# One weight ring for three stages, adaLN columns in one run, earlier merge weights, and GpSimd's low parts in the gate stage of a hybrid decoder block

## The chip, the cores and the metric

The kernel runs on one core of a Trainium2 chip. The metric is the device time of one execution in microseconds, as the median of several. The core's engines work beside each other and meet at semaphores: TensorE (PE) multiplies matrices, VectorE (DVE), ScalarE (ACT) and GpSimd (POOL) work element by element, and SyncE (SP) issues loads and stores. They share one memory on the chip, SBUF; PE's results land in PSUM, in eight banks of 128 x 512 numbers.

## What is computed

One decoder block on 512 tokens of width 1024, in float32. A token mixer (a gated short convolution and a gated delta rule, merged by sigmoid gates) is followed by a product-key retrieval of 128 experts for each token. Each has a norm before and after it, and shift, scale and gate from a vector c:

```python
mod = jax.nn.silu(c) @ w_ada[l] + b_ada[l]
sh1, sc1, gt1, sh2, sc2, gt2 = jnp.split(mod[:, None, :], 6, axis=-1)
h = rmsnorm(x, norm_pre_mix[l]) * (1.0 + sc1) + sh1
...
merged = jax.nn.sigmoid(gate_sc) * br_sc + jax.nn.sigmoid(gate_dn) * br_dn
...
x = x + gt1 * rmsnorm(y, norm_post_mix[l])
h = rmsnorm(x, norm_pre_ffn[l]) * (1.0 + sc2) + sh2
...
u = jnp.take(u_tab, ib, axis=0)
act = jax.nn.gelu(jnp.einsum('btd,bted->bte', hb, u), approximate=False)
vv = jnp.take(v_tab, ib, axis=0)
return jnp.einsum('bte,bted->btd', gb * act, vv)
...
x = x + gt2 * rmsnorm(y, norm_post_ffn[l])
```

## The kernel before

The program is a row of stages, each a block at whose end all engines meet: project (0 to 180 us), delta (to 407), merge (to 616), retrieve (to 1041), the gate stage (scatter_stage in the code, to 1296) and the expert stage. Within a stage each engine has its own list of instructions, written out by hand, and semaphores with counts order them; there is no scheduler.

A float32 matmul is made of three: each operand is split into a high part (ACT copies it in a shorter format) and a low part (the rest, a subtraction), and PE multiplies high by high, high by low and low by high. A weight tile of 128 x 1024 thus passes a load by SP, a copy by ACT, a subtraction and 24 matmuls. The loads go to rings of tiles, whose slots come free when the subtraction is done.

**Project stage.** DVE makes the adaLN numbers: mod_column multiplies one row tile of w_ada (128 x 1024, in a ring of AR = 6 tiles) by silu(c), which lies in PSUM (bank_pair), and sums along the row. Sixteen columns, shift and scale, are needed for h; 32 more come later. ACT squares the four token tiles of x (its line 364), DVE makes 1/std (rstd, line 437) and x times rstd (xn, line 440), PE turns it (xT), and ACT applies shift and scale (h_raw, line 380) and makes the high part (h_hi, line 383). This goes in four pairs of h tiles: in each, DVE makes four columns, a few small operations up to scale (line 449), then the two low parts h_lo (line 452). PE multiplies each h tile by the small weights w_ab (line 307), then runs the projection's tiles (line 318). At tile 10 the norms of q and k are inverted (RECIPROCAL, line 503), and PE spreads them (line 337).

**Delta and merge stage.** The weight ring wring goes on in delta. The merge stage has its own ring of two tiles (merge_w), its own high and low parts, and loads them from its start. There PE first turns the gates into rows (matmuls with diag, line 996, which DVE makes, line 1104, in two halves), then runs four rounds of six products (line 1005): two gates (h times weights, products 0 and 1) and one branch (product 2), twice. DVE makes the branches' low parts (line 1108) and joins the branches (lines 1117 to 1124). Last PE mixes: eight weight tiles (line 1028) into eight sums y; the last two tiles are used together, sum by sum. ACT squares each y (line 1086), and DVE and ACT add it to x with its norm.

**Gate stage.** It makes a dense matrix of gates and, beside it, 36 tiles of the product of h and the expert table u, and dots of h with u rows that were fetched. A loop of six iterations (NR) has eight units each. In a unit, DVE makes two sets of one-hot matrices: hot1 (line 1588, one TENSOR_TENSOR of 128 x 1024) and hot2 (line 1592, eight TENSOR_SCALAR of 128 x 128, compare with an index and multiply by a gate); then, in units 0, 1, 2, 4, 5 and 6, u's low part (line 1597, 128 x 1024); then one dot (line 1601), which reads a fetched row and h_own, both in SBUF. PE multiplies hot1 by hot2 (line 1624) and runs the unit's u tile (line 1633). POOL only fetches rows (line 198), each after the dot four before it has read its slot:

```python
if n >= R:
    pool.wait_ge(row_used, n - R + 1)
pool.indirect_dma_start(own_rows[:, n % R], None, tables[n // NS],
```

## Time and profile before

| | |
|---|---|
| median of 3 runs | 1945.85 us (1945.83 to 1947.31) |
| profiled execution | 1948.68 us, span 1946.8 us |
| mean granted clock of PE | 0.965 of full speed |
| PE busy | 1786.5 us, 92% of the span |
| DVE, ACT, POOL busy | 1339.8, 701.2, 757.5 us |

The span runs from the first to the last instruction of the profiled execution; what lies around it is 1.9 us. Busy shares are means over stages with different limits, so each stage is read by itself: by its own stretch of an engine's timeline, where a gap is shown with what ended it, and by tables of busy time by stretch.

### The profile page before, as it was taken

The numbers are of one execution on the slowest core, as the hardware profiler recorded it, in microseconds if no ns is written. First come the engines' busy times: TensorE is split into PE (matmuls) and PEld (weight loads), VectorE is DVE, ScalarE is ACT, GpSimd is POOL, SyncE is SP. The second block draws the span as 40 slices with busy tenths as digits, with TensorE's granted clock in tenths as the row PEclk, the third lists the DMA queues.
The fourth block names the chain that finished last, engine by engine and source line by source line (L and its number), as shares of the span: only waits on it lengthen the run. The fifth ranks groups of instructions, "written<-read, shape, count | busy, mean of one in ns | idle before, by whom it ended". The sixth has DMA issues, their size and how long they took to land. (4 is left out here: it accounts for less than half of the span.)

```text
span 1946.8 us, 31281 instructions
## 1 busy us (share of the span) xinstructions
PE 1786.5 (92%) x11421; PEld 1570.5 (81%) x11421; DVE 1339.8 (69%) x2857; ACT 701.2 (36%) x1041; POOL 757.5 (39%) x443
## 2 busy tenths in 40 slices
PE   2899899979995998999998999979999999999997
PEld 1566777868874787999998999969998888888886
DVE  4783555543323467878776999967787888777776
ACT  3432223333314323333333445433333333333333
POOL 0332233214432345777772333313455443333330
PEclk9898999989997999999998999989999999999999
DMA  7672010013322226888885999998789999988983
GB/s 256 228 256 87 24 35 13 2 55 97 97 87 101 73 87 205 291 291 285 290 280 173 304 313 302 312 315 287 262 326 331 360 370 368 328 322 317 327 319 114
DMA packets 178681, 432.51 MB, mean 222 GB/s; under 512 B 15752, under 2 KB 91656, under 8 KB 178464
## 3 DMA queue, kind: packets, MB, share of 16 engines
q1 hardware_dynamic: 125088, 273.71, 42.1%
q0 software_dynamic: 36864, 134.23, 19.2%
q10 hardware_dynamic: 16640, 23.36, 3.3%
q8 instruction: 57, 0.93, 0.2%
q14 instruction: 32, 0.26, 0.0%
HBM read 383.54 MB, written 47.71 MB: 222 GB/s over the span
## 5 line engine op out<-in xcount | busy, mean ns | idle before, releaser
L198 POOL DMA_INDIRECT own_rows<-in_peer_v_dram,own_row x128 | 214.4, 1675 | 328.7 <-DVE y_own L1888 310.0
L1384 POOL TENSOR_TENSOR piece_lo<-v_tile,piece_hi 128x1024 fp32r<-128x1024 f32 x84 | 202.0, 2405 | 153.8 <-ACT piece_hi L1314 153.7
L198 POOL DMA_INDIRECT own_rows<-in_u_rows_dram,own_row x128 | 161.8, 1264 | 246.9 <-DVE own_rows L1601 185.4
L1245 PE MATMUL bank<-h_hi,piece_hi 128*128 128x384 f32 (+1 forms) x672 | 237.2, 353 | 13.8 <-DVE h_lo L1490 7.0
L1245 PE MATMUL bank<-h_lo,piece_hi 128*128 128x384 f32 (+1 forms) x672 | 234.9, 350 | 0.0
L1245 PE MATMUL bank<-h_hi,piece_lo 128*128 128x384 f32 (+1 forms) x672 | 234.9, 350 | 0.0
L1798 PE MATMUL bank<-v_hi,coef_lo 128*128 128x512 f32 x512 | 199.7, 390 | 0.0
L1798 PE MATMUL bank<-v_lo,coef_hi 128*128 128x512 f32 x512 | 199.6, 390 | 0.0
L1798 PE MATMUL bank<-v_hi,coef_hi 128*128 128x512 f32 x512 | 199.2, 389 | 0.1
L1314 ACT ACTIVATE piece_hi<-v_tile 128x1024 fp32r<-128x1024 f32 x84 | 89.3, 1063 | 254.2 <-PE bank L1245 244.9
L1873 DVE TENSOR_TENSOR v_lo<-v_tile,v_hi 128x1024 fp32r<-128x1024 f32 x128 | 156.5, 1223 | 24.7 <-ACT v_hi L1829 22.8
L1888 DVE SCALAR_TENSOR_TENSOR y_own<-own_rows,own_coef,y_own 128x1024 f32<-128x1024 f32 x128 | 163.8, 1280 | 1.3 <-DMA own_rows<-in_peer_v_dram,own_row 0.2
L1829 ACT ACTIVATE v_hi<-v_tile 128x1024 fp32r<-128x1024 f32 x128 | 135.0, 1055 | 48.2 <-PE bank_pair L1798 48.2
L1245 PEld LDWEIGHTS bank<-h_hi,piece_hi 128*128 128x128 f32 x672 | 127.6, 190 | 21.4 <-issue 10.7
L1833 ACT ACTIVATE coef_hi<-coef 128x384 fp32r<-128x384 f32 x128 | 67.1, 524 | 211.5 <-DVE coef L1912 211.5
L1245 PEld LDWEIGHTS bank<-h_hi,piece_lo 128*128 128x128 f32 x672 | 127.3, 189 | 6.0
L1245 PEld LDWEIGHTS bank<-h_lo,piece_hi 128*128 128x128 f32 x672 | 127.5, 190 | 5.5
L1052 POOL TENSOR_TENSOR merge_w_lo<-merge_w,merge_w_hi 128x1024 fp32r<-128x1024 f32 x32 | 76.4, 2388 | 141.6 <-ACT merge_w_hi L1059 141.6
L1531 DVE SCALAR_TENSOR_TENSOR own_rows<-own_rows,bank_pair 128x1024 f32<-128x1024 f32 x64 | 77.8, 1216 | 52.0 <-DMA own_rows<-in_u_rows_dram,own_row 51.8
L1798 PEld LDWEIGHTS bank<-v_hi,coef_lo 128*128 128x128 f32 x512 | 96.1, 188 | 20.1
L1798 PEld LDWEIGHTS bank<-v_hi,coef_hi 128*128 128x128 f32 x512 | 96.1, 188 | 19.8 <-issue 0.5
L1798 PEld LDWEIGHTS bank<-v_lo,coef_hi 128*128 128x128 f32 x512 | 96.1, 188 | 19.5
(399 smaller groups left out, 4255.8 us busy)
## 6 DMA issues: line engine op xcount, KB each, us to landing
v_tile<-in_peer_v_dram SPq DMA_DIRECT2D x128, 512.0 KB, 5.3
v_tile<-in_peer_u_dram SPq DMA_DIRECT2D x68, 512.0 KB, 4.8
ada<-in_w_ada_dram SPq DMA_DIRECT2D x48, 512.0 KB, 5.2
gate_scratch<-gate_block SPq DMA_DIRECT2D x48, 512.0 KB, 6.5
gate_tiles<-gate_scratch SPq DMA_DIRECT2D x32, 768.0 KB, 6.8
gelu_scratch<-gelu_early ACTq DMA_DIRECT2D x104, 192.0 KB, 4.6
gelu<-gelu_scratch SPq DMA_DIRECT2D x104, 192.0 KB, 5.3
u_early<-in_peer_u_dram SPq DMA_DIRECT2D x36, 512.0 KB, 5.4
```

The source lines that it names most:

```text
L198: pool.indirect_dma_start(own_rows[:, n % R], None, tables[n // NS], bass.IndirectOffsetOnAxis(ap=own_row[:, n % NS:n % NS + 1], axis=0)). ...
L1052: nc.gpsimd.tensor_tensor(w_lo[:, b], wm[:, b], w_hi[:, b].bitcast(F32), ALU.subtract).then_inc(lo_ready, 1)
L1245: last = nc.tensor.matmul(out, ww[:, n % HR, k, :], x[:, k, 0:nt], start=(k == 0 and m == 0), stop=(k == KT - 1 and m == 2))
L1314: nc.scalar.activation(w_hi[:, n % HR], w[:, n % WR], ACT.Copy).then_inc(hi_ready, 1)
L1384: nc.gpsimd.tensor_tensor(w_lo[:, n % HR], w[:, n % WR], w_hi[:, n % HR].bitcast(F32), ALU.subtract).then_inc(lo_ready, 1)
L1531: nc.vector.scalar_tensor_tensor(rows[:, i % R], rows[:, i % R], 1.0, h_psum[:], ALU.mult, ALU.mult, accum_out=own_act[:, bass.ds(n, 1)]). ...
L1798: last = nc.tensor.matmul(y_bank(t, half)[:], w[:, j, t * P:(t + 1) * P], x[:, j, c], start=(first and n == 0), stop=(final and n == 2))
L1829: nc.scalar.activation(v_hi[:, e % G], vt[:, e % G], ACT.Copy).then_inc(v_hi_ready, 1)
L1833: nc.scalar.activation(c_hi[:, e % G], coef[:, e % 2], ACT.Copy).then_inc(c_hi_ready, 1)
L1873: return nc.vector.tensor_tensor(dst, src, hi.bitcast(F32), ALU.subtract)
L1888: nc.vector.scalar_tensor_tensor(y_own[:], rows[:, n % R], own_coef[:, n - NS:n - NS + 1], y_own[:], ALU.mult, ALU.add).then_inc(row_used, 1)
```

## The change

One ring of four tiles (weight_ring) lives through the whole kernel. It is wring in the first three stages and v_tile in the later ones. The merge's own ring and parts are gone: SP loads the merge's first four tiles during delta, and the first two are split there, POOL's part as the last work of its list.

In the project stage the adaLN ring has eight tiles. Each x tile has its own semaphore, so that ACT squares it when it has landed. DVE makes all sixteen columns without the low parts between them, and rstd and xn after column 5; the h_lo move to POOL. Six small loads are issued later on ACT's queue, one large one earlier. The norms are inverted at tile 9.

In the merge stage PE starts with products 0 and 1, the gates' rows come after them, and the last two mix tiles are used one after the other.

In the gate stage u's low parts move from DVE to POOL, each ahead of its unit's fetch, and the dots read h from bank_pair, in PSUM, in place of h_own.

```diff
+        ring = sb(top, "weight_ring", [P, WRING, D])
...
+            env["wring"] = ring[:].rearrange("p n (k m) -> p n k m", k=KT)
...
-    AR, K2 = 6, 2
+    AR, K2 = 8, 2
...
-        h_raw = sb(ctx, "h_raw1", [P, 2, T])
+        h_raw = g["scT"][:, 2:4, :]
...
-                    sp.dma_start(x_tok[:, t, :], a["x"][t * P:(t + 1) * P, :]).then_inc(s_x, 16)
+                    sp.dma_start(x_tok[:, t, :], a["x"][t * P:(t + 1) * P, :]).then_inc(s_x[t], 16)
...
-                    pe.wait_ge(*V.after(f"lo{k}"))
+                    pe.wait_ge(h_low, k + 1)
...
-                for n in range(N_HERE + 2):
+                def rest(n):
                     pool.wait_ge(hi_ready, n + 1)
                     nc.gpsimd.tensor_tensor(w_lo[:, n % 2], wring[:, n % WRING], w_hi[:, n % 2].bitcast(F32), ALU.subtract).then_inc(lo_ready, 1)
+
+                for k in range(KT):
+                    pool.wait_ge(*A.after(f"hi{k}"))
+                    nc.gpsimd.tensor_tensor(h_lo[:, k, :], h_raw[:, k % 2], h_hi[:, k, :].bitcast(F32), ALU.subtract).then_inc(h_low, 1)
+                    if k == KT - 3:
+                        rest(0)
+                for n in range(1, N_HERE + 2):
+                    rest(n)
 
...
-                act.wait_ge(s_x, 16 * TT)
                 for t in range(TT):
+                    act.wait_ge(s_x[t], 16)
...
-                    if k == KT - 2:
+                    if k == KT - 1:
                         split(1)
...
-                    if n == 10:
+                    if n == 9:
...
                         mod_column(n)
+                        if n == 5:
+                            dve.wait_ge(*A.after("std"))
+                            nc.vector.reciprocal(stat[:, 2, :], stat[:, 1, :]).then_inc(*V.step("rstd"))
+                            dve.wait_ge(*V.after("rstd"))
+                            for t in range(TT):
+                                nc.vector.tensor_scalar(xn[:, t * D:(t + 1) * D], x_tok[:, t, :], stat[:, 2, t:t + 1], None, ALU.mult).then_inc(*V.step(f"xn{t}"))
                     if k == 0:
-                        dve.wait_ge(*A.after("std"))
-                        nc.vector.reciprocal(stat[:, 2, :], stat[:, 1, :]).then_inc(*V.step("rstd"))
-                        dve.wait_ge(*V.after("rstd"))
-                        for t in range(TT):
-                            nc.vector.tensor_scalar(xn[:, t * D:(t + 1) * D], x_tok[:, t, :], stat[:, 2, t:t + 1], None, ALU.mult).then_inc(*V.step(f"xn{t}"))
                         dve.wait_ge(s_small, 16 * 9)
                     dve.wait_ge(ada_used, 2 * k + 2 * K2)
                     sh, sc = slice(SH1 + k, SH1 + k + K2), slice(SC1 + k, SC1 + k + K2)
...
-                    for j in range(k, k + K2):
-                        dve.wait_ge(*A.after(f"hi{j}"))
-                        nc.vector.tensor_tensor(h_lo[:, j, :], h_raw[:, j % 2], h_hi[:, j, :].bitcast(F32), ALU.subtract).then_inc(*V.step(f"lo{j}"))
...
+                for n in range(N0 + WRING, N_PROJ + WRING):
...
-                    sp.dma_start(wring[:, n % WRING], a["w_proj"][n]).then_inc(s_w[n % WRING], 16)
+                    sp.dma_start(wring[:, n % WRING], a["w_proj"][n] if n < N_PROJ else a["w_merge"][n - N_PROJ]).then_inc(s_w[n % WRING], 16)
...
+                rest(3 * TT + 1)
...
+                def rows():
+                    for n in range(2):
+                        pe.wait_ge(*V0.after(f"diag{n}"))
+                        for half in range(2):
+                            for k in range(HJ):
+                                last = nc.tensor.matmul(bank[4 + 2 * n + half][:, k * P:(k + 1) * P], C["ones"], diag[:, HJ * half + k, :], start=True, stop=True)
+                            last.then_inc(*E0.step(f"row{2 * n + half}"))
...
+                            if i == 0 and m == 1:
+                                rows()
...
-                for k in range(KT - 2):
-                    pe.wait_ge(lo_ready, NM + k + 1)
+                for k in range(KT):
+                    pe.wait_ge(lo_ready, B + NM + k + 1)
                     for t, half in outs:
                         if k == 0 and (t, half) in ((0, 0), (TT // 2, 0)):
                             pe.wait_ge(*V.after(f"lo{t // (TT // 2)}", n_loop - 1))
-                        last = mix(k, k % 2, t, half, k == 0, False)
-                    last.then_inc(piece_done, 1)
-                pe.wait_ge(lo_ready, NW)
-                for t, half in outs:
-                    mix(KT - 2, 0, t, half, False, False)
-                    mix(KT - 1, 1, t, half, False, True).then_inc(*E2.step(f"y{half}_{t}"))
+                        last = mix(k, k % 2, t, half, k == 0, k == KT - 1)
+                        if k == KT - 1:
+                            last.then_inc(*E2.step(f"y{half}_{t}"))
+                    if k < KT - 1:
+                        last.then_inc(piece_done, 1)
 
             @block.gpsimd
             def _(pool):
...
-                        if u in tile_of:
-                            m = tile_of[u]
-                            dve.wait_ge(hi_ready, i * U_ITER + (m + 1))
-                            nc.vector.tensor_tensor(w_lo[:, m % 2], w[:, m % WR], w_hi[:, m % 2].bitcast(F32), ALU.subtract).then_inc(lo_ready, 1)
                         for d in range(u * DOT_ITER // NU, (u + 1) * DOT_ITER // NU):
                             n = i * DOT_ITER + (PH * DOT_HEAD + d)
                             dve.wait_ge(row_landed[d % R], i * (16 * DOT_ITER // R) + (16 * (PH * DOT_HEAD // R + d // R) + 16))
-                            nc.vector.scalar_tensor_tensor(rows[:, d % R], rows[:, d % R], 1.0, h_own[:], ALU.mult, ALU.mult,
+                            nc.vector.scalar_tensor_tensor(rows[:, d % R], rows[:, d % R], 1.0, h_psum[:], ALU.mult, ALU.mult,
                                                            accum_out=own_act[:, bass.ds(n, 1)]).then_inc(row_used, 1)
...
-                for n in range(PH * DOT_HEAD + R, U_DONE + R):
-                    fetch(pool, n)
+                n = PH * DOT_HEAD + R
+                for i in range(NR):
+                    for u in range(NU):
+                        if u in tile_of:
+                            m = tile_of[u]
+                            pool.wait_ge(hi_ready, i * U_ITER + m + 1)
+                            nc.gpsimd.tensor_tensor(w_lo[:, m % 2], w[:, m % WR], w_hi[:, m % 2].bitcast(F32), ALU.subtract).then_inc(lo_ready, 1)
+                        while n - R < PH * DOT_HEAD + i * DOT_ITER + (u + 1) * DOT_ITER // NU:
+                            fetch(pool, n)
+                            n += 1
```

How the lists of instructions stand, at three places. DVE at the start of the project stage (before, then after): line 428 (441 after) is a column, 444 to 449 (458 to 463) the small operations up to scale, 437 (450) rstd, 440 (453) xn.

```order
L428 SCALAR_TENSOR_TENSOR ada,mod<-ada,bank_pair 128x1024 x4
L437 RECIPROCAL stat<-stat 128x4
L440 TENSOR_SCALAR xn<-x_tok,stat 128x1024 x4
L444 TENSOR_TENSOR mod<-mod,b_ada 128x2
L445 TENSOR_TENSOR mod<-mod,b_ada 128x2
L447 TENSOR_SCALAR scale<-mod 128x2
L449 TENSOR_TENSOR scale<-scale,norms 128x2
L452 TENSOR_TENSOR h_lo<-h_raw,h_hi 128x512 x2
L428 SCALAR_TENSOR_TENSOR ada,mod<-ada,bank_pair 128x1024 x4
```

The same place after the change:

```order
L441 SCALAR_TENSOR_TENSOR ada,mod<-ada,bank_pair 128x1024 x4
L458 TENSOR_TENSOR mod<-mod,b_ada 128x2
L459 TENSOR_TENSOR mod<-mod,b_ada 128x2
L461 TENSOR_SCALAR scale<-mod 128x2
L463 TENSOR_TENSOR scale<-scale,norms 128x2
L441 SCALAR_TENSOR_TENSOR ada,mod<-ada,bank_pair 128x1024 x2
L450 RECIPROCAL stat<-stat 128x4
L453 TENSOR_SCALAR xn<-x_tok,stat 128x1024 x4
L441 SCALAR_TENSOR_TENSOR ada,mod<-ada,bank_pair 128x1024 x2
```

The low parts h_lo are gone from DVE, and six columns stand ahead of rstd in place of four.

PE at the start of the merge stage, after the change (before, the two rows with diag were the stage's first matmuls); the names: bank and bank_pair are PSUM, wring_hi and wring_lo a weight's parts, branches_hi and branches_lo those of the two mixers' outputs.

```order
L1014 MATMUL bank<-h_lo,wring_hi 128x512
L1014 MATMUL bank<-h_hi,wring_lo 128x512
L1004 MATMUL bank<-diag,cst 128x128 x8
L1004 MATMUL bank_pair<-diag,cst 128x128 x8
L1014 MATMUL bank<-branches_hi,wring_hi 128x512
L1014 MATMUL bank<-branches_lo,wring_hi 128x512
```

The rows of gates moved behind the first two products, which read only h and the weights.

POOL at the start of the gate stage, before: line 198 is a fetch.

```order
L1217 UNCONDITIONAL_BRANCH
L1604 UNCONDITIONAL_BRANCH
L198 DMA own_rows<-in_u_rows_dram,own_row 128x1024 x48
L1581 UNCONDITIONAL_BRANCH
L1775 UNCONDITIONAL_BRANCH
```

The same place after the change; line 199 is a fetch, line 1636 a low part of u.

```order
L1621 UNCONDITIONAL_BRANCH
L1636 TENSOR_TENSOR u_early_lo<-u_early,u_early_hi 128x1024
L199 DMA own_rows<-in_u_rows_dram,own_row 128x1024
L1636 TENSOR_TENSOR u_early_lo<-u_early,u_early_hi 128x1024
L199 DMA own_rows<-in_u_rows_dram,own_row 128x1024
L1636 TENSOR_TENSOR u_early_lo<-u_early,u_early_hi 128x1024
L199 DMA own_rows<-in_u_rows_dram,own_row 128x1024 x2
```

Low parts and fetches take turns on POOL now; the low part of a unit stands behind the fetch that waits for the dot of the unit before.

## Rows read from the trace of the kernel before

**Rows 1.** The page, part 1: an engine's busy us, share of the span, instructions.
```profile
PE 1786.5 (92%) x11421; PEld 1570.5 (81%) x11421; DVE 1339.8 (69%) x2857; ACT 701.2 (36%) x1041; POOL 757.5 (39%) x443
```

**Rows 2.** PE's timeline, start: us, duration, engine, line, operation [idle before <-releaser].
```profile
39.57 0.60 PE L307 MATMUL bank<-h_hi,wab_parts 128*40 128x512 f32 x1 [4.92 <-DVE h_lo L452]
61.59 0.63 PE L318 MATMUL bank<-h_hi,wring_hi 128*128 128x512 f32 x1
```

**Rows 3.** ACT's and DVE's timeline, start, in the same columns.
```profile
18.39 1.06 ACT L364 ACTIVATE xn<-x_tok 128x1024 f32<-128x1024 f32 x1 [9.57 <-DMA x_tok<-in_x_dram]
24.30 0.18 DVE L437 RECIPROCAL stat<-stat 128x4 f32<-128x4 f32 x1 [11.17 <-ACT stat L367]
28.59 0.78 ACT L380 ACTIVATE h_raw<-bank,mod,scale 128x512 f32<-128x512 f32 x1 [4.32 <-PE bank L294]
37.35 0.78 ACT L380 ACTIVATE h_raw<-bank,mod,scale 128x512 f32<-128x512 f32 x1 [5.99 <-DVE scale L449]
```

**Rows 4.** Table by stretches: busy us of each engine, clock, DMA share, GB/s.
```profile
20.00:25.00 5.00, 0.00 (x0) 0.00 (x0) 0.67 (x2) 4.24 (x8) 0.00 (x0) 1.00 1.02 407
25.00:30.00 5.00, 2.60 (x13) 2.63 (x14) 2.72 (x8) 1.38 (x3) 0.00 (x0) 1.00 0.02 9
```

**Rows 5.** DVE's lines by form, project stage (0 to 180 us): busy, mean ns.
```profile
L428 DVE SCALAR_TENSOR_TENSOR ada<-ada,bank_pair 128x1024 f32<-128x1024 f32 x48 | 56.0, 1216 | 7.6 <-ACT bank_pair L358 7.6
L440 DVE TENSOR_SCALAR xn<-x_tok,stat 128x1024 f32<-128x1024 f32 x4 | 2.7, 750 | 0.0
```

**Rows 6.** PE's timeline at the norms.
```profile
142.05 3.78 PE L337 MATMUL bank<-norm,sel 16*128 16x512 f32 x4 [3.23 <-DVE norm L503]
152.89 1.55 PE L337 MATMUL bank<-norm,sel 16*128 16x512 f32 x3
```

**Rows 7.** PE's and DVE's timeline at the merge's start.
```profile
414.65 3.33 DVE L1104 TENSOR_TENSOR diag<-cst,gate 128x1024 f32<-128x1024 f32 x1
422.59 0.49 PE L1005 MATMUL bank<-h_hi,merge_w_hi 128*128 128x512 f32 x1 [0.77 <-DVEq L1110]
433.61 0.39 PE L1005 MATMUL bank<-branches_hi,merge_w_hi 128*128 128x512 f32 x1
```

**Rows 8.** PE's and ACT's timeline at the merge's end.
```profile
594.15 0.80 PE L1028 MATMUL bank<-merge_w_hi,merged_hi 128*128 128x512 f32 x1 [3.56 <-POOL merge_w_lo L1052]
599.64 0.60 ACT L1086 ACTIVATE merge_work<-bank 128x512 f32<-128x512 f32 x1 [1.78 <-PE bank L1028]
```

**Rows 9.** Table by stretches: one iteration of the gate stage, columns as above.
```profile
1086.18:1127.66 41.48, 39.80 (x274) 39.42 (x273) 41.48 (x95) 19.99 (x30) 13.49 (x8) 1.00 0.97 308
```

**Rows 10.** DVE's and POOL's timeline, one unit of the gate stage.
```profile
1137.19 1.20 DVE L1601 SCALAR_TENSOR_TENSOR own_rows<-own_rows,h_own 128x1024 f32<-128x1024 f32 x1
1138.67 1.69 POOL L198 DMA_INDIRECT own_rows<-in_u_rows_dram,own_row  x1 [3.78 <-DVE own_rows L1601]
1139.47 2.12 DVE L1592 TENSOR_SCALAR gated_i<-cst,idxT,gateT 128x128 f32<-128x128 f32 x8
1139.98 0.42 DVE L1592 TENSOR_SCALAR gated_i<-cst,idxT,gateT 128x128 f32<-128x128 f32 x1
1141.52 1.21 DVE L1597 TENSOR_TENSOR u_early_lo<-u_early,u_early_hi 128x1024 fp32r<-128x1024 f32 x1
```

**Rows 11.** POOL's lines by form, retrieve stage (800 to 1000 us).
```profile
L198 POOL DMA_INDIRECT own_rows<-in_u_rows_dram,own_row x47 | 45.1, 960 | 6.8 <-issue 1.2
```

**Rows 12.** POOL's and DVE's timeline, merge stage.
```profile
440.47 2.39 POOL L1052 TENSOR_TENSOR merge_w_lo<-merge_w,merge_w_hi 128x1024 fp32r<-128x1024 f32 x1 [3.13 <-ACT merge_w_hi L1059]
440.57 2.84 DVE L1119 TENSOR_TENSOR merge_work<-merge_work 128x512 f32<-128x512 f32 x1
444.12 0.69 DVE L1124 TENSOR_TENSOR merged_lo<-merge_work,merged_hi 128x512 f32 x1
```

**Rows 13.** POOL's and DVE's timeline, delta stage.
```profile
205.77 1.19 POOL L686 TENSOR_TENSOR CT<-LT,cst 128x256 f32<-128x256 f32 x1
206.29 5.53 DVE L872 TENSOR_TENSOR PT<-AT,cst 128x256 f32<-128x256 f32 x2
```

More of the change, by code:

```diff
@@ L1006, in products @@
                     return last
-                with pe.Fori(0, n_loop) as i:
+                for i in range(n_loop):
                     for b in range(2):
-                        pe.wait_ge(*V.after(f"dn{b}", i, 1))
+                        if i:
+                            pe.wait_ge(*V.after(f"dn{b}", i, 1))
                         if b == 1:
@@ L1054, in _, with split @@
+                for b in range(2, WRING):
+                    rest(b, B + b + 1)
+                with pool.Fori(1, NW // WRING) as i:
+                    for b in range(WRING):
+                        rest(b, i * WRING + (B + b + 1))
             @block.scalar
             def _(act):
-                def split(b, landed):
-                    act.wait_ge(s_m[b], landed)
-                    nc.scalar.activation(w_hi[:, b], wm[:, b], ACT.Copy).then_inc(hi_ready, 1)
-                for b in range(2):
-                    split(b, 16)
+                def split(m):
+                    n = B + m
+                    act.wait_ge(s_w[n % WRING], 16 * (n // WRING) + 16)
+                    nc.scalar.activation(w_hi[:, n % 2], wring[:, n % WRING], ACT.Copy).then_inc(hi_ready, 1)
@@ L1063, in _, with rows @@
                 for n, x in enumerate((scT, oT)):
                     nc.scalar.activation(br_hi[:, n], x[:], ACT.Copy).then_inc(br_ready, 1)
-                for n in range(4):
-                    act.wait_ge(*E0.after(f"row{n}"))
-                    dst = (row_mix, row_ffn)[n // 2]
-                    nc.scalar.activation(dst[:, 512 * (n % 2):512 * (n % 2) + 512], bank[4 + n][:], ACT.Copy).then_inc(*A0.step(f"row{n}"))
-                with act.Fori(0, n_loop) as i:
+                def rows():
+                    for n in range(4):
+                        act.wait_ge(*E0.after(f"row{n}"))
+                        dst = (row_mix, row_ffn)[n // 2]
+                        nc.scalar.activation(dst[:, 512 * (n % 2):512 * (n % 2) + 512], bank[4 + n][:], ACT.Copy).then_inc(*A0.step(f"row{n}"))
@@ L1070, in _ @@
+                for i in range(n_loop):
                     for m in range(6):
                         b, n = m // 3, m % 3
[L1072 to L1073 removed]
+                        act.wait_ge(piece_done, B + i * 6 + m + 1)
+                        split(i * 6 + m + 2)
                         if n < 2:
[L1075 removed]
+                            if i:
+                                act.wait_ge(*V.after(f"dn{b}", i, 1))
@@ L1076, in _ @@
                             nc.scalar.activation(sg[:, b, n, :], bank[4 * b + n][:], ACT.Sigmoid).then_inc(sg_ready, 1)
-                with act.Fori(0, KT // 2 - 1) as i:
-                    for b in range(2):
-                        act.wait_ge(piece_done, i * 2 + (NM + b + 1))
-                        split(b, i * 16 + 8 * NM + 32)
+                        if i == 0 and m == 1:
+                            rows()
+                for k in range(KT - 2):
+                    act.wait_ge(piece_done, B + NM + k + 1)
+                    split(NM + k + 2)
```

93 lines of the change are left out of this document (40 added, 53 removed).

## The prediction

> **What bounds the kernel.** I read first the busy shares [rows 1]: TensorE (PE) is busy 1786.5 of 1946.8 us, so only two things can pay: PE's own gaps, and a stretch in which another engine sets the pace. Then PE's timeline, for its gaps. Those that the change touches lie at the start (the first projection matmul is at 61.59 us, behind four gaps like the one of 4.92 [rows 2]), at the norms (3.23 [rows 6]), at the merge's start (product 0 only at 422.59 [rows 7]) and at its end (3.56 [rows 8]). Last, the table by stretches of the gate stage [rows 9]: an iteration takes 41.48 us, of which DVE is busy 41.48 and PE 39.80. There DVE is the bound, and PE has only 1.7 us per iteration to give. Six such iterations make the 36 low parts.
>
> **Start.** For each pair of h tiles ACT waits 5.99 us for DVE's scale [rows 3], since DVE makes four columns (1.14 from start to start, 1.22 each), then waits for h_hi and subtracts two h_lo. Meanwhile the DMA engines stand idle (9 GB/s from 25 us on, after 407 [rows 4]): the ring's six slots are full. After, the squares start as each x tile lands, so three of four (1.04 apart) no longer stand behind the last x (18.39): rstd could start at 24.30 − 3.1 = 21.2. DVE has two more columns first; at 407 GB/s 524 KB land in 1.29 us, so these arrive at 19.7 and 21.0 and end at 22.1. Then as before: from rstd to the first h took 28.59 − 24.30 = 4.29 [rows 3], so h0 comes at 26.4. The four xn (0.75 each at most) end at 25.1; columns 6 to 15 follow without a break, ten at 1.14 and some 0.6 of small operations for each of three pairs: scale6 at 25.1 + 11.4 + 1.8 = 38.3. Columns land every 1.29 us, the last near 34, ahead of DVE. h6 and h7 take ACT some 1.36 each, as in before, so h_hi7 ends at 41.0. POOL makes the low part: of 512 elements, for which DVE takes 0.69 where 1024 take 1.21 [rows 10, 12]; by that ratio POOL's 2.39 for 1024 [rows 12] becomes 1.36, an estimate. Three matmuls later, the first projection matmul is at about 43.4, not 61.59: **−18.2** (−15 to −20). These h_lo stand beside DVE columns that read one operand from PSUM, whose mean over all 48 of the stage is 1216 ns [rows 5], though POOL's weight parts run beside many. The first weight tiles queue behind the sixteenth column on SP and land near 35, before their split; the small loads that ACT now issues after its first function hide under its wait of 9.57 for x [rows 3]. If columns wait for loads after all, each costs up to 1.29 in a pair, 3 to 5 in all.
>
> **Norms.** RECIPROCAL is one tile earlier, so PE no longer waits 3.23, and the tile behind it, at the lower clock from 145.8 to 152.89, 7.1 us, takes 5.5 (the two products between 422.59 and 433.61 took 5.5 each [rows 7]). A new wait for the spread norms may appear, of 1 us by the place of its issue: −3.23 − 1.6 + 1.0 = **−3.8** (−2.5 to −4.8) [rows 6].
>
> **Merge.** Before, product 0 starts at 422.59, behind DVE's second diag, which took 3.33 beside POOL's low part [rows 7] where the same size takes 1.21 [rows 10]. After, POOL makes two weights' low parts at delta's end, which delays the meeting of the engines by some 0.6; product 0 starts at 408.3 in before's time, and its first 6 us run slow, as PE does after gaps (its first matmul after 594.15 takes 0.80 [rows 8]); product 1 ends at 422. Then come the diag matmuls, but DVE's second diag is again blocked by a low part, and the branches' low parts (some 2.3 each, twice a TT of 1024) follow it, so product 2 starts at 430.6 to 431.2 rather than 433.61. With slow clock behind that new gap: **−1.5** (0 to −3). At the end the last two weights are used one by one, so PE needn't wait 3.56 for both, but the y's all come in the last pass. The tail is a chain from the second square on (599.64 before [rows 8]; after, about 597.5): **−2.1** (−1 to −4).
>
> **Gate stage.** A unit of DVE is dot and hot1 at 1.14 each (2.28 from the dot's start to the first hot2), eight hot2 in 2.05, and in six of eight units the low part, 1.14 [rows 10]: 6 × 5.47 + 2 × 4.33 = 41.48 [rows 9]. The change takes the 1.14 away. If POOL could make low parts at no cost to DVE, DVE would need 34.6 and PE's 39.8 would be the bound: −1.7 per iteration, −10 in six.
>
> But a POOL subtraction of 1024 (2.39) and a DVE operation with two SBUF inputs don't run side by side: L1119 takes 2.84 beside one, where L1124, of the same size, takes 0.69 [rows 12]; it ends just after POOL does, so 2.39 of POOL cost DVE 2.15. POOL also keeps its place in front of DVE's queued work: while it works from L686 on, two L872 need 5.53 [rows 13]. What is in doubt is hot2, a TENSOR_SCALAR with one tensor, in SBUF; no row has a POOL subtraction beside one. Two readings say that it uses both of DVE's paths to SBUF. Such an operation on 1024 elements from SBUF takes 750 ns, where one that reads a PSUM operand takes 1216 [rows 5]: nearly twice the rate. And of the hot2's after a dot one takes 0.42 just while POOL's fetch runs, though eight need no more than 2.05 [rows 10], and that fetch takes 1.69 here but 960 ns on average in the retrieve stage, whose DVE work is of other kinds [rows 11]. So POOL and hot2 do hold each other up, and POOL gets in between two hot2's.
>
> Where does the subtraction fall? In POOL's new order it stands behind the fetch that waits for the dot before. That fetch starts at 1138.67, 0.34 after DVE left the dot, and lasts 1.69 [rows 10], so the subtraction starts 2.03 after the dot, in the midst of the hot2's (1.14 to 3.2 after it). Its high part is ready by then: DVE's own low part, at 3.2 after the dot, never waited for one, and ACT makes it as early as before. The next dot, which now reads PSUM and would run beside a subtraction, is still behind the remaining hot2's. So DVE loses 2.2 and saves 1.14: a unit takes 6.5, an iteration 47.8, and 36 × (2.2 − 1.14) = **+38**. The ends: 2.0, if some of the block falls into DVE's time between operations, gives +31; 2.45, POOL's whole duration and a restart, +47.
>
> The Trainium skill has a rule for it (SBUF — State Buffer, section "Who interferes with whom"): two SBUF inputs contend with GpSimd's reads; tensor_scalar can enter a mode with both port pairs and then contends too; the one that issues first keeps the shared pair for its whole instruction. Rows 12 agree for the first; for a subtraction beside a tensor_scalar no run here shows it yet. The same section says that an operation with one SBUF input outside such a mode doesn't contend: by that hot2 would be free, which is the second case below.
>
> **Sum.** On the profiled run (1948.7): −18.2 − 3.8 − 1.5 − 2.1 + 38 = +12.4, thus 1961; the same step from the median of 1945.85 gives **1958**. With the terms' ends: +1 to +26.
>
> **The cases.** (1) Subtractions block hot2's: slower, 1958; for it, rows 10 to 12. The sign turns where a subtraction costs DVE less than 1.14 + 25.6/36 = 1.85. Chance 0.66. (2) hot2 runs free beside POOL: gate stage −10, sum −36, **1910**; against it the stretched hot2 and fetch. 0.11. (3) POOL can't get in until DVE's dot, as DVE keeps its paths from one hot2 to the next: the subtraction (2.39) covers the dot (1.14) and blocks hot1 for 1.2; a unit takes 4.33 + 1.2 = 5.53, the stage +2, sum −23, **1922**; against it, the fetch's entering between hot2's. 0.11. (4) Part of it overlaps, for a cost of 1.2 to 1.6 each: the stage +2 to +17, sum −23 to −9, about **1930**. 0.08. (5) The block is longer or PE's clock falls in its new waits: stage +50 and more, sum over +24, **1970** or more. 0.04. That the change does less than it says at the start (columns that wait for loads) costs 3 to 5 in any case and lies inside the ranges.
>
> **Chances and range.** A measurement tells about 0.2% (3.9 us). Case 1 ends above +3.9 except for about 0.05 of its 0.66; with (5) slower has 0.66, same 0.06 (with a little of case 4), faster the rest, 0.28. The range runs from 1918, which takes in case 3 and leaves out case 2, to 1970; the likeliest case's own range is 1947 to 1972.
>
> **What would show it.** The first projection matmul near 43.4; the merge's product 2 near 433.61 − 22.0 − 1.5 = 410; in the gate stage an iteration of about 48, in each unit with a tile one hot2 stretched to some 2.5, POOL's subtraction about 2 us behind the dot, and PE at 39.8 of the 48. If the iteration is 39.8 with PE busy throughout, case 2 holds; if hot1 is the one that is stretched and the iteration is about 41.9, case 3. The forecast is wrong if no hot2 stretches, or if the start saves less than 15.

## The result, and the profile after

The changed kernel takes 1981.24 us, the median of four runs (1976.57 to 1983.67), against 1946.58 before (four runs: the three ahead of the prediction, and one more at 1951.69): a ratio of 1.0169, with an interval of 1.0143 to 1.0196. That is slower, as forecast, but by 34.7 us where 12.4 were forecast, and outside the range of 1918 to 1970. The profiled run took 1982.67, its span is 1980.9, 34.1 longer than before.

The page of the changed kernel, part 1, answers to [rows 1]: PE stays the engine with the largest share, and POOL has gained 95 us.

```profile
PE 1806.0 (91%) x11421; PEld 1588.8 (80%) x11421; DVE 1391.3 (70%) x2813; ACT 692.0 (35%) x1034; POOL 852.5 (43%) x487
```

PE's timeline of the changed kernel, at the points where stages or the terms of the sum meet (start us, us, engine, line, operation, [idle before <-releaser]); it answers to [rows 2], [rows 6] and [rows 7]. L340 spreads the norms; the rows at 122.78 and 130.60 are the first and the second group of it.

```profile
43.95 0.65 PE L310 MATMUL bank<-h_hi,wab_parts 128*40 128x512 f32 x1 [4.12 <-POOL h_lo L352]
46.59 0.63 PE L321 MATMUL bank<-h_hi,wring_hi 128*128 128x512 f32 x1
122.78 1.98 PE L340 MATMUL bank<-norm,row_ffn 16*128 16x512 f32 x4
130.60 1.98 PE L340 MATMUL bank<-norm,row_ffn 16*128 16x512 f32 x4 [0.17 <-DVE qkvT L489]
159.73 0.47 PE L715 MATMUL bank_pair<-h_hi,wring_hi 128*128 128x512 f32 x1 [4.74 <-PEq L268]
390.84 0.76 PE L1014 MATMUL bank<-h_hi,wring_hi 128*128 128x512 f32 x1 [1.59 <-PEq L618]
413.58 0.47 PE L1014 MATMUL bank<-branches_hi,wring_hi 128*128 128x512 f32 x1 [0.89 <-DVEq L1130]
598.01 0.48 PE L1254 MATMUL bank<-cst,own_rows 128*128 128x128 f32 x1 [16.28 <-DVE own_rows L1507]
1342.48 0.69 PE L1813 MATMUL bank<-h_hi,u_hi 128*128 128x384 f32 x1 [12.80 <-DVE u_lo L1898]
```

Set beside the same points of before, this is a ledger of the 34.1 us:

| stretch, on PE | before | after | difference |
|---|---|---|---|
| to the first projection matmul | 61.59 | 46.59 | −15.0 |
| to delta's first matmul | 118.9 | 113.1 | −5.8 |
| delta, to its last matmul | 225.6 | 229.1 | +3.5 |
| to the merge's product 2 | 27.5 | 24.8 | −2.7 |
| to the retrieve stage's first matmul | 186.3 | 184.4 | −1.9 |
| to the gate stage's first matmul | 426.7 | 425.5 | −1.2 |
| gate stage, to the expert stage's first matmul | 262.6 | 319.0 | **+56.4** |
| expert stage to the end | 637.6 | 638.4 | +0.8 |

Up to the gate stage's start the kernel is 23.1 us shorter, and the gate stage eats that more than twice. The table by stretches for one iteration of the changed gate stage (columns as in [rows 9]):

```profile
1051.27:1102.77 51.50, 43.45 (x273) 42.46 (x273) 51.50 (x89) 19.99 (x30) 27.83 (x14) 0.93 0.84 247
```

It takes 51.50 us, not 41.48; DVE is still busy without a break, PE for 43.45, partly at a lower granted clock (0.93). DVE's and POOL's timelines in one unit with a low part, and then in a unit without one, answer to [rows 10]:

```profile
1052.28 1.22 DVE L1609 TENSOR_TENSOR hot_i<-cst,idxT 128x1024 f32<-128x1024 f32 x1
1052.63 1.70 POOL L199 DMA_INDIRECT own_rows<-in_u_rows_dram,own_row  x1 [3.04 <-DVE own_rows L1618]
1053.67 3.17 DVE L1613 TENSOR_SCALAR gated_i<-cst,idxT,gateT 128x128 f32<-128x128 f32 x1
1054.35 2.40 POOL L1636 TENSOR_TENSOR u_early_lo<-u_early,u_early_hi 128x1024 fp32r<-128x1024 f32 x1
1058.31 1.21 DVE L1618 SCALAR_TENSOR_TENSOR own_rows<-own_rows,bank_pair 128x1024 f32<-128x1024 f32 x1
...
1066.62 1.22 DVE L1609 TENSOR_TENSOR hot_i<-cst,idxT 128x1024 f32<-128x1024 f32 x1
1066.97 1.70 POOL L199 DMA_INDIRECT own_rows<-in_u_rows_dram,own_row  x1 [3.04 <-DVE own_rows L1618]
1067.75 2.14 DVE L1613 TENSOR_SCALAR gated_i<-cst,idxT,gateT 128x128 f32<-128x128 f32 x8
1069.81 1.21 DVE L1618 SCALAR_TENSOR_TENSOR own_rows<-own_rows,bank_pair 128x1024 f32<-128x1024 f32 x1
```

One hot2, the second, takes 3.17 us. The order is as foreseen: the dot, the fetch, the subtraction behind it, a stretched hot2. From hot1 to the dot's start are 6.03 us in the first unit and 3.19 in the second, so here a subtraction costs DVE 2.84 us, more than its own 2.40. Over all 36 the mean is 2.75. The hot2 that is held started at 1053.67 and would have ended 0.33 later, at 1054.00; it hung before the subtraction is recorded as started (1054.35). In the unit without a subtraction, the same fetch does no such thing: its eight hot2's take 2.14.

### The profile page after: what moved, and what is told of

Its sections match the earlier page's. It is cut to its first block and busy times, and to the rows that moved or that the text cites. A ratio compares the mean times of both kernels' runs of the same rounds, so it can differ in the third digit from the quotient of the medians.

```text
span 1980.9 us, 31119 instructions
## 1 busy us (share of the span) xinstructions
PE 1806.0 (91%) x11421; PEld 1588.8 (80%) x11421; DVE 1391.3 (70%) x2813; ACT 692.0 (35%) x1034; POOL 852.5 (43%) x487
## 5 line engine op out<-in xcount | busy, mean ns | idle before, releaser
L1404 POOL TENSOR_TENSOR piece_lo<-weight_ring,piece_hi 128x1024 fp32r<-128x1024 f32 x84 | 201.9, 2404 | 149.8 <-ACT piece_hi L1334 149.7
L1613 DVE TENSOR_SCALAR gated_i<-cst,idxT,gateT 128x128 f32<-128x128 f32 x384 | 201.5, 599 | 0.0
L1334 ACT ACTIVATE piece_hi<-weight_ring 128x1024 fp32r<-128x1024 f32 x84 | 89.2, 1062 | 253.0 <-PE bank L1265 245.6
L1898 DVE TENSOR_TENSOR v_lo<-weight_ring,v_hi 128x1024 fp32r<-128x1024 f32 x128 | 156.6, 1223 | 24.5 <-ACT v_hi L1854 22.6
L1649 PE MATMUL bank<-gated_i,hot_i 128*128 128x128 f32 x768 | 109.4, 302 | 48.1 <-DVE gated_i L1613 48.1
L1854 ACT ACTIVATE v_hi<-weight_ring 128x1024 fp32r<-128x1024 f32 x128 | 135.0, 1055 | 48.1 <-PE bank_pair L1823 48.1
L1649 PEld LDWEIGHTS bank<-gated_i,hot_i 128*128 128x128 f32 x768 | 103.7, 214 | 54.3 <-DVE gated_i L1613 49.9
L1062 POOL TENSOR_TENSOR wring_lo<-weight_ring,wring_hi 128x1024 fp32r<-128x1024 f32 x30 | 71.7, 2391 | 112.2 <-ACT wring_hi L1076 112.2
```

The source lines that it names most:

```text
L1334: nc.scalar.activation(w_hi[:, n % HR], w[:, n % WR], ACT.Copy).then_inc(hi_ready, 1)
L1404: nc.gpsimd.tensor_tensor(w_lo[:, n % HR], w[:, n % WR], w_hi[:, n % HR].bitcast(F32), ALU.subtract).then_inc(lo_ready, 1)
L1613: last = nc.vector.tensor_scalar(hot2[:, u % RH, t, :], C["iota"], idxT[:, 1, at], gateT[:, at], ALU.is_equal, ALU.mult)
L1649: last = nc.tensor.matmul(bank[2 * (u % 2) + t // 4][:, t % 4 * P:(t % 4 + 1) * P], hot1[:, u % RH, t, :], hot2[:, u % RH, t, :], start=Tr ...
L1854: nc.scalar.activation(v_hi[:, e % G], vt[:, e % G], ACT.Copy).then_inc(v_hi_ready, 1)
L1898: return nc.vector.tensor_tensor(dst, src, hi.bitcast(F32), ALU.subtract)
```

## The experiments

Two questions are open. First, is the loss in the gate stage alone, and do DVE and POOL share a path there, as the prediction said? Second, why some 2.83 and not 2.2? Theory 1: a subtraction takes 2.0 to 2.4 from DVE, and the rest comes from its standing ready directly behind the fetch. Theory 2: a subtraction costs 2.83 wherever it starts. Where no count of runs is given, a kernel ran once, so the length of its gate stage, read from its trace, says more than its total, in which the delta stage alone differs by up to 7 us.

**The new front with the gate stage of before.** Low parts on DVE, h_own in the dots, fetches alone on POOL (the last is not shown):

```diff
+                        if u in tile_of:
+                            m = tile_of[u]
+                            dve.wait_ge(hi_ready, i * U_ITER + (m + 1))
+                            nc.vector.tensor_tensor(w_lo[:, m % 2], w[:, m % WR], w_hi[:, m % 2].bitcast(F32), ALU.subtract).then_inc(lo_ready, 1)
...
-                            nc.vector.scalar_tensor_tensor(rows[:, d % R], rows[:, d % R], 1.0, h_psum[:], ALU.mult, ALU.mult,
+                            nc.vector.scalar_tensor_tensor(rows[:, d % R], rows[:, d % R], 1.0, h_own[:], ALU.mult, ALU.mult,
...
```

> The changed kernel with the gate stage of before: low parts back on DVE, dots read h_own in SBUF, POOL only fetches. It tells the front's part of the change from the gate stage's. If the whole loss comes from the gate stage (which grew by 56.4 us from trace to trace, while its start came 23.1 earlier): about 1946.6 - 23 = 1923, gate stage 268, iterations of 41.5. If the front loads the gate stage too (shared ring, other clock): above 1930, with iterations longer than 41.5.

Measured: 1922.97 us (four runs) against 1947.18, a ratio of 0.9867 (0.985 to 0.9885). The gate stage takes 262.7 us, as before. The front alone is worth 24.2 us and does nothing to the gate stage.

**The gate stage of the change in the kernel before.** The edit is that of the diff's last two parts.

> The kernel before with the gate stage of the change alone: low parts on POOL, dots from PSUM. If the parts add up: 1946.6 + 56 = 2003, iterations of 51, one hot2 of about 3.15 us in each unit with a low part. If the stage's loss needs the new front: clearly under 2000.

Measured: 2004.2 us, the gate stage 319.0, to the tenth what it takes in the change. The two halves add up: −24.2 and +57.0 make +32.8, against +34.7 for both.

**A low part that waits for its unit's hot2's.**

```diff
                             pool.wait_ge(hi_ready, i * U_ITER + m + 1)
+                            pool.wait_ge(*V.after(f"unit{u}", i))
```

> The changed kernel, but POOL's low part also waits until the unit's last hot2 is done, so it starts beside the dot that reads PSUM and not behind a fetch. Theory 1 (a subtraction holds DVE's second path for its own 2.4 us; the other 0.4 of the 2.83 us come from standing ready directly behind the fetch): it covers the dot's 1.14 at no cost and blocks hot1 for 1.3, a unit takes 5.65, an iteration 42.5, the stage +6 on before, total about 1930. Theory 2 (each subtraction takes 2.83 us from DVE wherever it starts): 1.7 left after the dot, unit 6.0, iteration 44.7, total about 1943. If the dot from PSUM is blocked too: as the change, about 1980.

Measured: 1926.42 us, the gate stage 268.7, 6.1 more than before, as theory 1 has it. DVE's and POOL's timeline:

```profile
1110.36 1.20 DVE L1618 SCALAR_TENSOR_TENSOR own_rows<-own_rows,bank_pair 128x1024 f32<-128x1024 f32 x1
1110.58 2.39 POOL L1637 TENSOR_TENSOR u_early_lo<-u_early,u_early_hi 128x1024 fp32r<-128x1024 f32 x1 [1.37 <-DVE gated_i L1613]
1111.50 2.55 DVE L1609 TENSOR_TENSOR hot_i<-cst,idxT 128x1024 f32<-128x1024 f32 x1
```

The dot, which reads h from PSUM, takes its 1.20 right beside the subtraction. hot1, with two operands in SBUF, is held for the rest: 2.55 rather than 1.22. One semaphore wait on POOL takes 55 us off the changed kernel, but the gate stage stays 6 us longer than with the low parts on DVE.

**A low part ahead of the fetch.** POOL waits for the same dot, but subtracts first and fetches then:

```diff
+                            if n > PH * DOT_HEAD + R:
+                                pool.wait_ge(row_used, n - R + 1)
                             nc.gpsimd.tensor_tensor(w_lo[:, m % 2], w[:, m % WR], w_hi[:, m % 2].bitcast(F32), ALU.subtract).then_inc(lo_ready, 1)
-                        while n - R < PH * DOT_HEAD + i * DOT_ITER + (u + 1) * DOT_ITER // NU:
+                        if i or u:
                             fetch(pool, n)
...
```

> The changed kernel, but POOL's low part stands ahead of the fetch of the unit before and waits for the same dot; it starts by a semaphore in hot1, not queued behind a fetch. Theory 1: it waits for hot1's end, then blocks the first hot2 for some 2.4: unit 6.7, iteration 48.8, total about 1967. Theory 2 (2.83 wherever it starts): unit 7.15, iteration 51.5, as the change, about 1981.

Measured: 1955.7 us, the gate stage 294.8. Neither number was met: theory 2 is out by 25 us, and theory 1, with 2.4 for a subtraction, by 11. The timeline:

```profile
1111.70 1.23 DVE L1609 TENSOR_TENSOR hot_i<-cst,idxT 128x1024 f32<-128x1024 f32 x1
1111.94 3.21 POOL L1638 TENSOR_TENSOR u_early_lo<-u_early,u_early_hi 128x1024 fp32r<-128x1024 f32 x1 [2.53 <-DVE own_rows L1618]
1112.84 2.38 DVE L1613 TENSOR_SCALAR gated_i<-cst,idxT,gateT 128x128 f32<-128x128 f32 x1
```

Here POOL is the one that waits first: its 3.21 hold 0.8 of waiting for hot1. Then one hot2 takes 2.38, which is 2.05 more than its 0.33. A subtraction that isn't queued behind a fetch costs DVE 2.05 (2.04 to 2.12 in all units but the first, which holds two).

**Each low part made twice.** POOL writes a first copy to a spare tile:

```diff
...
+                            if i * U_ITER + m:
+                                pool.wait_ge(lo_ready, i * U_ITER + m)
+                            nc.gpsimd.tensor_tensor(w_twice[:], w[:, m % WR], w_hi[:, m % 2].bitcast(F32), ALU.subtract)
                             nc.gpsimd.tensor_tensor(w_lo[:, m % 2], w[:, m % WR], w_hi[:, m % 2].bitcast(F32), ALU.subtract).then_inc(lo_ready, 1)
```

> The changed kernel with each of the 36 low parts made twice by POOL (the first copy goes to a spare tile that nobody reads). The first still stands behind a fetch, the second behind the first. Theory 1 (the excess over 2.4 comes once, from the place behind the fetch): the pair costs DVE 2.83 + 2.40 = 5.23 us, a unit takes 9.55, an iteration 65.9, total about 1981 + 86 = 2067. Rival (each subtraction has its own excess): 5.66 per pair, total about 2083.

Measured: 2067.53 us, on theory 1's number. One hot2 now spans both subtractions:

```profile
1115.96 1.68 POOL L199 DMA_INDIRECT own_rows<-in_u_rows_dram,own_row  x1 [2.63 <-DVE own_rows L1619]
1117.00 5.39 DVE L1614 TENSOR_SCALAR gated_i<-cst,idxT,gateT 128x128 f32<-128x128 f32 x1
1117.66 2.35 POOL L1639 TENSOR_TENSOR u_twice<-u_early,u_early_hi 128x1024 fp32r<-128x1024 f32 x1
1119.96 2.34 POOL L1640 TENSOR_TENSOR u_early_lo<-u_early,u_early_hi 128x1024 fp32r<-128x1024 f32 x1
```

5.39 against 3.17: the second subtraction adds 2.2, and the excess comes once. DVE, whose hot2 started at 1117.00, doesn't get in between two subtractions that stand one behind the other.

**A low part that starts in the midst of the hot2's, by a semaphore.** The fourth hot2 counts up a semaphore, and POOL waits for it:

```diff
...
+                            if t == 3:
+                                last.then_inc(mid, 1)
...
+                            pool.wait_ge(mid, i * NU + u + 1)
```

> The changed kernel, but POOL's low part also waits for the fourth of the unit's eight hot2's, so it starts by a semaphore in the midst of the hot2's, some 0.3 us behind the end of the fetch. Theory 1 (excess only where the subtraction stands ready directly behind the fetch): one hot2 is held for 2.0 to 2.4, unit 6.4 to 6.7, total 1955 to 1967. Rival (a start inside the run of hot2's costs 2.83, and only a start in hot1 costs 2.05): unit 7.15, total about 1981.

Measured: 1954.57 us, at the lower end of theory 1's 1955 to 1967, the gate stage 296.0. DVE and POOL around the subtraction's start (the DVE row holds two hot2's, of which the second is the held one):

```profile
1112.16 2.65 DVE L1614 TENSOR_SCALAR gated_i<-cst,idxT,gateT 128x128 f32<-128x128 f32 x2
...
1112.38 2.34 POOL L1640 TENSOR_TENSOR u_early_lo<-u_early,u_early_hi 128x1024 fp32r<-128x1024 f32 x1 [0.36 <-DVE gated_i L1614]
```

Two hot2's end 0.26 apart and 0.33 long, so they should take 0.59; 2.65 is 2.06 more. The subtraction starts in the run of hot2's, as in the change, 0.36 us behind the fetch rather than 0.02, and costs 2.06 rather than 2.83. So the excess of 0.8 belongs to standing ready behind the fetch.

The changed kernel itself shows the same. In two of its units ACT finished the high part only as the fetch ended, so the subtraction was not ready earlier; this is one, ACT's row first:

```profile
1163.31 1.06 ACT L1667 ACTIVATE u_early_hi<-u_early 128x1024 fp32r<-128x1024 f32 x1 [4.14 <-PE bank L1658]
...
1162.76 1.70 POOL L199 DMA_INDIRECT own_rows<-in_u_rows_dram,own_row  x1 [3.05 <-DVE own_rows L1618]
1164.48 2.43 POOL L1636 TENSOR_TENSOR u_early_lo<-u_early,u_early_hi 128x1024 fp32r<-128x1024 f32 x1
...
1163.55 4.22 DVE L1613 TENSOR_SCALAR gated_i<-cst,idxT,gateT 128x128 f32<-128x128 f32 x8
```

The fetch lasts 1.70 as ever and the subtraction starts 0.02 behind it, but the eight hot2's take 4.22, only 2.09 more than undisturbed (from hot1 to the dot 5.28 rather than 3.19). In the other such unit the cost is 2.13, and the gate stage of the change in the kernel before has two more, with 2.08 and 2.09. In the 32 units whose high part was there 1.2 us or more before, it is 2.76 to 2.86 (the first unit holds two subtractions). It is not the place in the list that costs 0.7 more, but being ready while the fetch still runs.

**iota in PSUM.** The index row that hot1 and hot2 compare with lies in PSUM in place of h; the dots read h_own. POOL's order stays that of the change.

```diff
...
+        iota = h_psum[:, 0:P]
...
+                nc.vector.tensor_copy(iota, C["iota"]).then_inc(iota_ready, 1)
+                dve.wait_ge(iota_ready, 1)
...
-                        nc.vector.tensor_tensor(hot1[:, u % RH], C["iota"].unsqueeze(1).to_broadcast([P, UT, P]),
+                        nc.vector.tensor_tensor(hot1[:, u % RH], iota.unsqueeze(1).to_broadcast([P, UT, P]),
...
-                            last = nc.vector.tensor_scalar(hot2[:, u % RH, t, :], C["iota"], idxT[:, 1, at], gateT[:, at], ALU.is_equal, ALU.mult)
+                            last = nc.vector.tensor_scalar(hot2[:, u % RH, t, :], iota, idxT[:, 1, at], gateT[:, at], ALU.is_equal, ALU.mult)
```

> The changed kernel with the row of indices (iota) that hot1 and hot2 compare with copied to PSUM, in place of h; the dots read h_own in SBUF again. Order of POOL as in the change. If hot2 is held because it uses both of DVE's paths to SBUF: no hot2 is stretched any more; a hot2 from PSUM is somewhat slower (0.32 apart by a guess from TENSOR_SCALAR rows that read PSUM), the subtraction ends after the hot2's and holds the dot for some 0.7, unit 5.5, iteration 43, total about 1931. If hot2 is held for another reason (its place in the queue, a semaphore): still one hot2 of 3.15, total 1981 or more.

Measured: 1911.79 us, the gate stage 255.7: better than either number, and 7 us less than with the low parts on DVE (262.7). The timeline and the table of a stretch:

```profile
1113.82 1.21 DVE L1613 TENSOR_TENSOR hot_i<-bank_pair,idxT 128x1024 f32<-128x1024 f32 x1
1114.16 0.94 POOL L199 DMA_INDIRECT own_rows<-in_u_rows_dram,own_row  x1 [3.87 <-DVE own_rows L1622]
1114.95 2.63 DVE L1617 TENSOR_SCALAR gated_i<-bank_pair,idxT,gateT 128x128 f32<-128x128 f32 x8
1115.12 2.39 POOL L1640 TENSOR_TENSOR u_early_lo<-u_early,u_early_hi 128x1024 fp32r<-128x1024 f32 x1
1117.50 1.21 DVE L1622 SCALAR_TENSOR_TENSOR own_rows<-own_rows,h_own 128x1024 f32<-128x1024 f32 x1
```

```profile
1059.00:1099.00 40.00, 40.00 (x282) 40.00 (x281) 40.00 (x91) 20.30 (x31) 21.99 (x14) 1.00 0.93 320
```

No hot2 is held. Eight take 2.63 beside the subtraction (2.12 from SBUF, beside a fetch alone [rows 10]), and the fetch is back at 0.94 from 1.70, as in [rows 11]. The dot from SBUF isn't held in this unit: since the fetch is shorter, the subtraction ends at 1117.51, just as the dot starts. In two units of an iteration, where the subtraction waits for ACT and ends later, the dot is held by 0.2 to 0.4. PE is busy for all of the 40 us, but so is DVE, whose operations follow each other without a wait; so which of the two sets the pace is not shown.

**The same with the low part ahead of the fetch.** The edit joins this one and that of the low part ahead of the fetch.

> As the run with iota in PSUM, and POOL's low part ahead of the fetch, so that it starts with the dot's end and lies beside hot1 and the hot2's, which all read PSUM. Theory of the paths: nothing of DVE is held, unit 4.85, DVE 38.8 per iteration, so PE's 39.8 is the bound: 10 us less than with the low parts on DVE, total about 1913. If operations from PSUM are held too: unit 6.4 or more, total 1955 or more.

Measured: 1915.49 us, the gate stage 256.6, 0.9 more than in the other order. With the index row of hot1 and hot2 in PSUM the order, worth 24 us in the change (319.0 against 294.8), hardly matters.

**Small operations at the start.** In DVE's and POOL's timeline of the changed kernel, the first row is the last of the sixteen columns; the tiny addition behind it takes 1.91 us beside POOL's weight part:

```profile
37.43 1.22 DVE L441 SCALAR_TENSOR_TENSOR ada<-ada,bank_pair 128x1024 f32<-128x1024 f32 x1
38.23 2.36 POOL L348 TENSOR_TENSOR wring_lo<-weight_ring,wring_hi 128x1024 fp32r<-128x1024 f32 x1
38.69 1.91 DVE L458 TENSOR_TENSOR mod<-mod,b_ada 128x2 f32<-128x2 f32 x1
```

The experiment, with the gate stage of before, makes the small operations column by column with a pointer:

```diff
-                    nc.vector.tensor_tensor(mod[:, sh], mod[:, sh], b_ada[:, sh], ALU.add).then_inc(*V.step(f"shift{k}"))
-                    nc.vector.tensor_tensor(mod[:, sc], mod[:, sc], b_ada[:, sc], ALU.add).then_inc(*V.step(f"scale_b{k}"))
+                    for name, at in (("shift", SH1 + k), ("scale_b", SC1 + k)):
+                        for j in range(K2):
+                            last = nc.vector.tensor_scalar(mod[:, at + j:at + j + 1], mod[:, at + j:at + j + 1], b_ada[:, at + j:at + j + 1], None, ALU.add)
+                        last.then_inc(*V.step(f"{name}{k}"))
...
+                    for j, name in enumerate(("scale_p", "scale")):
+                        nc.vector.tensor_scalar(scale1[:, k + j:k + j + 1], mod[:, SC1 + k + j:SC1 + k + j + 1], 1.0, norms[:, 0, k + j:k + j + 1],
+                                                ALU.add, ALU.mult).then_inc(*V.step(f"{name}{k}"))
```

> The new front with the gate stage of before, and at the start of the project stage the two-input additions of b_ada (128 x 2) and the product with norms are made column by column as TENSOR_SCALAR with one tensor and a pointer. In the trace of the change two of these additions took 0.85 and 1.91 us beside POOL's subtractions. If that wait is what brought the first projection matmul to 46.6 instead of 43.4: it comes at about 44.2 (1.8 + 0.7 less, two small operations more per pair). If the small TENSOR_SCALAR's are held as well: no change, 46.6.

Measured: 1916.84 us; a total that a difference this small can't be read from, so the trace decides, DVE first, then POOL and PE:

```profile
38.60 0.58 DVE L460 TENSOR_SCALAR mod<-mod,b_ada 128x1 f32<-128x1 f32 x4
39.22 0.33 DVE L464 TENSOR_SCALAR scale<-mod,norms 128x1 f32<-128x1 f32 x2
39.47 1.05 DVE L467 TENSOR_SCALAR neg_sel<-small 8x8 f32<-8x8 f32 x1
...
38.14 2.36 POOL L348 TENSOR_TENSOR wring_lo<-weight_ring,wring_hi 128x1024 fp32r<-128x1024 f32 x1
...
45.06 0.63 PE L321 MATMUL bank<-h_hi,wring_hi 128*128 128x512 f32 x1
```

The additions are no longer held beside the same POOL operation, and the projection starts at 45.06 rather than 46.5 (the run with the new front alone): 1.4 less where 2.4 were expected, as the six operations of a pair take some 0.3 longer than four undisturbed ones (0.87 against 0.55 from start to the next column), in each of three pairs. A TENSOR_SCALAR of 8 x 8 that follows is held until POOL ends (1.05; in the change, with POOL at rest, 0.15).

**Both together.** The change with iota in PSUM and the small operations by column.

> The change with iota in PSUM (the fastest gate stage so far) and the small additions at the start column by column. If both hold: about 1911 less 2, so 1909 to 1912, ratio to before about 0.982; DVE no longer the bound in the gate stage, PE busy in over 95% of its iterations.

Measured: 1913.67 us (five runs, 1910.21 to 1914.59) against 1949.09, a ratio of 0.9819 (0.9804 to 0.9833). That is just above the 1909 to 1912 expected, and faster than both kernels. The run with iota alone lies in the same range, so the small operations add nothing that shows in the total. That DVE is no longer the bound is not shown: in a stretch of 40 us both PE and DVE are busy throughout.

## Why the prediction was wrong

**The term that failed** is the gate stage's price: "DVE loses 2.2 and saves 1.14 ... 36 × (2.2 − 1.14) = +38", with an upper end of 2.45. Measured were 2.84 in the unit shown and 2.75 on average, and 36 × (2.75 − 1.14) = 58; the stage grew by 56.4, five iterations in its middle by 9.7 each on average (51.50 or 50.7 against 41.48) and the rest of it by 7.8. The mechanism was right in each part that can be seen: the subtraction behind the fetch, in the midst of the hot2's, one hot2 held, the dot no help. The 2.2 came from cases in which POOL's subtraction started by a semaphore, or behind another subtraction [rows 12, 13]; in such cases the runs measure 2.05, 2.06 and, for a second subtraction, 2.2, so the price was sound there. In the change it stands ready behind a fetch, and then DVE is held from before its recorded start: 2.76 to 2.86. "Its high part is ready by then" was a step of the prediction, taken as harmless; it is what costs the 0.7. I had read no row of before with that sequence (the retrieve stage has it, at 760 to 772 us, but beside DVE work that isn't held at its start, so it gives no price), and the upper end was taken from POOL's recorded duration as if a hold couldn't begin earlier. Why it begins earlier, whether the fetch keeps what it has or the next instruction claims it ahead, isn't settled; only that being ready during the fetch makes the difference.

**What was in doubt and came out as taken**: that a hot2 and POOL's subtraction hold each other up. The change's own rows show it, and iota in PSUM undoes it, with the same order on POOL: from 3.17 to none held, and the fetch from 1.70 to 0.94. So it hangs on the operand in SBUF; that a hot2 then uses both of DVE's paths is the reading that fits, not a thing that a row shows. The Trainium skill's rule (SBUF — State Buffer, section "Who interferes with whom") that a tensor_scalar in a two-port mode contends with GpSimd and is fully blocked by one that issued first agrees with the held hot2; its other rule, that an instruction with at most one SBUF input outside such a mode doesn't contend, agrees with the eight hot2's in 2.63 beside a subtraction, and with the dot of 1.20.

**The start**: −15.0 for −18.2, the very end of its range. The squares, rstd and xn went as worked out (the first h at 26.56 for 26.4, an h_lo on POOL 1.3). Missed were the small additions with two operands in SBUF: the same contention, now between POOL's work and DVE's small operations, 0.85 and 1.91 us where 0.16 is undisturbed, together 2.4 of the 3.2 that are missing. I had asked only whether the columns contend. The trace of before had a row that showed it, at the merge's start beside POOL's low part; the same operation took 0.17 five us earlier:

```profile
412.97 1.65 DVE L1102 TENSOR_TENSOR gate<-mod,norms 128x8 f32<-128x8 f32 x1 [3.87 <-PE bank L996]
```

**Norms**: the wait of 3.23 is gone, as said; the stretch to delta gave 5.8 for 3.8. The wait for the spread norms that I charged with 1.0 is 0.17. The first group of spreading matmuls, for which I had counted nothing, takes 1.98 rather than 3.78, as the clock granted behind the gap was 0.50, the lower of its two levels, and is 1.00 now that PE comes to them without a gap. The tile behind that group gained 1.4, but the tile behind the second group lost as much: 7.2 at a clock of 0.76. The rest, 1.1, came ahead of the norms, where PE's clock rose sooner (0.97 rather than 0.93 on average over the first 13.4 us of the projection).

**Merge**: product 2 came 2.7 earlier relative to delta's end for 1.5, within its bounds; the second diag, expected to be held again, was not (1.22), and the 128 x 8 gate ahead of it was, for 1.71, as it had been before (1.65). Its end gave 1.9 for 2.1.

**Delta** was taken as unchanged and took 3.5 more in this profile. Over the eight profiles that share the new start it lasts 222.4 to 229.2 us; before had 225.6. In one stretch of it, with some 325 matmuls in each, PE was busy for 29.16 us at a granted clock of 0.83 here, and for 26.02 at 0.94 before. The run with the old front and the new gate stage took 222.7. So nothing shows that this is an effect of the change, and the front's sum of −25.6 is better read from the timed runs without the gate stage's part: −24.2.

**The rivals**: hot2 free beside POOL (1910) was wrong for this kernel, and is what the kernel with iota in PSUM does (1911.8). POOL waiting for the dot (1922) is what the kernel with one more semaphore does (1926.4). Case 5, a longer block, had a chance of 0.04, and is what happened. The sign had some room: even with a cost of 2.05 or 2.06 the kernels took 1955.7 and 1954.6, against 1946 to 1947 before. The range's upper end of 1970 was too low, as it left out what a hold may cost beyond the other engine's recorded time. The ends were also added up wrongly: those of the terms give −0.8 to +28.5, not +1 to +26, so the likeliest case reached to 1974 by its own terms; 1981 lies outside of that too.

## What to carry to other kernels

Before work moves from DVE to POOL, list what DVE does in the microseconds after POOL's operation becomes ready: here TENSOR_TENSOR with two SBUF operands, and TENSOR_SCALAR from SBUF on more than one column, stood still meanwhile, down to a 128 x 2 addition. Either start POOL's operation by a semaphore when DVE reads from PSUM, or put the operand that is used most into PSUM; here a row of 128 numbers took 69 us off the changed kernel, and the move of the low parts, a loss of 56 us, became a gain of 7. A price measured in one order of POOL's queue doesn't hold in another: bound it by the longest hold, not by the operation's own time.

## What the runs showed of the hardware that was not expected

A POOL subtraction of 2.40 us holds DVE for 2.76 to 2.86 when it has stood ready behind an indirect DMA, and for 2.04 to 2.13 when it becomes ready only as the DMA ends or later. Two subtractions in a row hold a waiting DVE operation for both, 5.39 in all. An indirect DMA on POOL takes 0.94 beside DVE work that reads PSUM and 1.70 beside hot2's from SBUF, and while a subtraction waits for a hot1 in progress, its recorded time contains the wait (3.21). A TENSOR_SCALAR on one column isn't held beside POOL, one of 8 x 8 is (0.15 undisturbed, 1.05 held); an addition of 128 x 2 with two operands in SBUF is, too (0.16 undisturbed, 1.91 held).
